# A trunk layer on one core: granule 0 multiplied tile by tile behind each token tile's turns, constants and norm weights loaded right behind the first tile

## The chip, the cores and the metric

The kernel runs on one core of a Trainium2 chip. The core has five engines that run side by side and meet at semaphores: TensorE (matrix products, shown as PE, its weight loads as PEld), VectorE (DVE), ScalarE (ACT), GpSimd (POOL) and SyncE (SP), which here only issues transfers. TensorE writes to eight banks of PSUM; the other data lie in SBUF, 128 partitions wide. The metric is the time of one execution on the device in microseconds, taken as the median of several runs.

## The reference, cut to what matters

One layer of a hybrid decoder trunk over 512 tokens of width 1024, in float32:

```python
h = rms_norm(x, norm1_w)
y = h @ w_in                      # 1024 x 3852, feeds three kinds of heads
x = x + mixer(y) @ w_out          # FoX attention, retention, gated delta rule
h = rms_norm(x, norm2_w)
x = x + hier_moe(h)               # top-1 of 4 groups, top-2 of 8 experts in it, SwiGLU
out = rms_norm(x, final_norm_w)
```

The change touches only the first two lines: the norm of the tokens, `x * rsqrt(mean(x*x) + eps) * norm1_w`, and the first part of the product with `w_in`.

## The kernel before

**Tiles.** The 512 tokens are four token tiles (t = 0 to 3) of 128 rows in `X0`. `w_in` is cut into 15 column groups of 256 or 260 columns, each in two halves of the depth (4 chunks of 128 rows each): these 30 pieces are the granules. Granules 0 and 1 are the two halves of the first group ("zb"), which is of kind "n": the tokens are the rows of the result. `w_out` gives eight further granules.

**Exact products from rounded parts.** A float32 value is split in a high part (rounded to the format that TensorE multiplies fast) and a low part (the rest). Each product is three: high by high, high by low, low by high. For the weights of granule g, SP loads `raw[g % 3]` (line 546), ScalarE writes `whi[g % 2]` (`weight_high`, line 1035), GpSimd writes `wlo[g % 2]` (`weight_low`, line 1306). From granule 2 on, `weight_high(g)` waits until TensorE is done with granule g - 2.

**The front of the program.** For each token tile: ScalarE squares and sums the rows (line 1051) and takes a root (line 1054), VectorE takes the reciprocal (line 1446) and multiplies with the norm weights `n1b` (line 1447, which the wait on `s_n1` ahead of the loop guards). TensorE turns the tile: eight 128x128 transposes against `ident` from the constants, four to a bank, so two banks `("xT", t, 0)` and `("xT", t, 1)` per tile (line 801). ScalarE copies each bank to `hHi` (high part, line 1063), VectorE subtracts it from the bank and writes `hLo` (low part, line 1455), which frees the bank. TensorE's products of a granule of kind "n" are, for each token tile, 4 chunks x 3 terms = 12 matmuls of 260 columns (line 704), so 48 for granule 0.

**Order.** Nothing is scheduled by a program: each engine runs its instructions in the order in which the code writes them, and a wait holds all that stands behind it on that engine. Banks are given out ahead by `tensor_orders`: list `a` goes round banks 0 to 3, list `b` round banks 4 to 7. Before, all turns of all tiles stand ahead of granule 0 on TensorE; on SP the order of the first loads is token tile 0, the constants that stay, tile 1, norm weights, tiles 2 and 3, the weights of granules 0, 1 and 2, the rest of the constants and six small parameters.

Behind the front, TensorE goes through the granules 0 to 29 with further tasks between them, then attention and retention, the product with `w_out`, the router and the experts, whose weights (96 MB) are streamed by SP.

Of the kernel before, what the change touches and what calls it, by code (L numbers as in the profile page):

```python
# [32 lines left out]
P = 128  # L33
# [85 lines left out]
def tensor_orders():  # L119

    a, b = [("par",)] + [("xT", t, i) for t in range(T) for i in range(2)], []
    for g in range(GR_IN):
# [123 lines left out]
def build(nc, consts, x, n1w, w_in, foxb, convw, alog, dtb, gnw, w_out, n2w, rgw, rgb, rew, reb,  # L246
# [13 lines left out]
    with ExitStack() as ctx:  # L260
# [272 lines left out]
        def _(sp):  # L533
            for t in range(T):
                sp.dma_start(X0[:, t, :], x[0, t * P:(t + 1) * P, :]).then_inc(s_x[t], 16)
                if t == 0:
                    sp.dma_start(CT[:, 0:NSTAY], consts[:, 0:NSTAY]).then_inc(s_const, 16)
                if t == 1:
                    sp.dma_start(n1b[:, :], n1w[0:1, :].broadcast_to([P, D])).then_inc(s_n1, 16)

# [8 lines left out]

            for g in range(3):  # L550
                granule(g)
# [117 lines left out]
        def _(pe):  # L669
# [9 lines left out]
            def end(ins, name):  # L679
                ins.then_inc(full[BANK[name][0]], 1)  # L680

            def granule(g):
                pe.wait_ge(wlo_done, g + 1)
                n, at, parts, chunks, _, w, kind = GRANULES[g]
                hi, lo = part(whi[g % 2], g), part(wlo[g % 2], g)
                for b in range(T if kind == "n" else 2):
                    name = ("y", n, b)
                    ps = begin(name) if at == 0 else psum(name)
                    if g == 0:
                        wait_read(pe, ("xT", b, 0))  # L690
                        wait_read(pe, ("xT", b, 1))
                    for c, kc in enumerate(chunks):
                        if kind == "n":
                            tk = slice(b * P, (b + 1) * P)
                            o = ps[:, 0:w]
                            terms = ((hHi[:, kc, tk], hi[:, c, :]), (hHi[:, kc, tk], lo[:, c, :]),
                                     (hLo[:, kc, tk], hi[:, c, :]))
                        else:
                            ch = slice(b * P, (b + 1) * P)
                            o = ps[:, :]  # L700
                            terms = ((hi[:, c, ch], hHi[:, kc, :]), (hi[:, c, ch], hLo[:, kc, :]),
                                     (lo[:, c, ch], hHi[:, kc, :]))
                        for i, (l, r) in enumerate(terms):
                            m = pe.matmul(o, l, r, start=(at == 0 and c == 0 and i == 0),  # L704
                                          stop=(at == parts - 1 and kc == chunks[-1] and i == 2), skip_group_check=True)
                    if at == parts - 1:
                        end(m, name)
                if at < parts - 1:
                    m.then_inc(half_used, 1)
# [87 lines left out]
            end(pe.transpose(begin(name)[:, 0:48], PW48[:, :], ident[0:48, 0:48]), name)  # L797
            for t in range(T):
                pe.wait_ge(xn_done, t + 1)
                for i in range(2):  # L800
                    four(("xT", t, i), lambda c, o: pe.transpose(o, X0[:, t, (4 * i + c) * P:(4 * i + c + 1) * P], ident))
            for g in range(GR_IN):
# [235 lines left out]
        def _(act):  # L1038
# [9 lines left out]
            act.activation(rs[0:1, 0:1], rs[0:1, 0:1], ACT.Sqrt)  # L1048
            for t in range(T):
                act.wait_ge(s_x[t], 16)  # L1050
                link(act.activation(junk[:, :], X0[:, t, :], ACT.Square, accum_out=ssx[:, t:t + 1]))
                if t == 0:
                    act.wait_ge(s_const, 16)
                act.activation(ssx[:, t:t + 1], ssx[:, t:t + 1], ACT.Sqrt, scale=1.0 / D, bias=eps).then_inc(ssx_done, 1)
            weight_high(act, 0)
            weight_high(act, 1)
            wait_full(act, ("par",))
            release(act.activation(PCW[:, :, :].rearrange("p k b -> p (k b)"), pb[BANK[("par",)][0]][:, 0:48], ACT.Copy), ("par",))
            for t in range(T):
                for i in range(2):  # L1060
                    name = ("xT", t, i)
                    wait_full(act, name)
                    act.activation(hHi[:, 4 * i:4 * i + 4, t * P:(t + 1) * P],
                                   psum(name)[:, :].rearrange("p (c n) -> p c n", n=P), ACT.Copy).then_inc(hhi_done, 1)

            def evac(n):
# [359 lines left out]
        def _(dve):  # L1426
# [16 lines left out]
            dve.wait_ge(s_n1, 16)  # L1443
            for t in range(T):
                dve.wait_ge(ssx_done, t + 1)
                link(dve.reciprocal(rx[:, t:t + 1], ssx[:, t:t + 1]))
                dve.scalar_tensor_tensor(out=X0[:, t, :], in0=X0[:, t, :], scalar=rx[:, t:t + 1], in1=n1b[:, :],
                                         op0=ALU.mult, op1=ALU.mult).then_inc(xn_done, 1)
            for t in range(T):
                for i in range(2):  # L1450
# [5 lines left out]
                                          hHi[:, cs, tk].bitcast(F32), ALU.subtract)  # L1456
                    release(j, name)

            def evac(n):
# [469 lines left out]
```

## Time and profile before

| | us |
|---|---|
| median of 3 runs | 659.39 (659.12 to 659.80) |
| the profiled execution, its own time | 661.15 |
| its span (first to last instruction) | 659.3 |
| TensorE busy | 575.4 (87%) |
| VectorE busy | 248.9 (38%) |
| ScalarE busy | 198.1 (30%) |
| GpSimd busy | 173.9 (26%) |
| mean granted TensorE clock | 0.969 of full speed |

The profile is one execution. Its page gives the busy time of each engine, the span in 40 slices, the chain of work that ended last (each step followed back to what released it) and the costliest groups of instructions. L704 is line 704 of the kernel. Matmuls overlap: two that start 0.12 us apart can each be shown as 0.28 us long, so their rate is read from their starts. "Idle before <-releaser" is how long the engine stood ahead of an instruction, and what ended it.

### The profile page before, as it was taken

To read this page: it belongs to the slowest core of one execution; us is meant where nothing else is said; L and a number is where in the kernel's file an instruction comes from. 1 tells how busy PE (TensorE), PEld (TensorE's weight loads), DVE (VectorE), ACT (ScalarE), POOL (GpSimd) and SP (SyncE) were. 2 spreads that over 40 slices of the span, in tenths; PEclk is the share of its full clock that TensorE was granted. 3 is DMA by queue.
4 is the path that set the end of the run, shared out by engine and by line. 5 is a ranking of instruction groups with operands and counts; after the bars stand their busy time and mean duration, and the time that the engine had idled before them with its cause. 6 is when DMAs were issued, how large, how long until landed. Compare 5 with 4: busy or idle time off the path is not lost.

```text
span 659.3 us, 11770 instructions
## 1 busy us (share of the span) xinstructions
PE 575.4 (87%) x4816; PEld 445.5 (68%) x4816; DVE 248.9 (38%) x614; ACT 198.1 (30%) x428; POOL 173.9 (26%) x114
## 2 busy tenths in 40 slices
PE   2999979999998999999789974999999997777782
PEld 1998867799998888768567974566656654444440
DVE  4316433483215621467632135232332332221127
ACT  6345434443323162444421631111211211111113
POOL 1344332272258422400423301012112111111003
PEclk9999999999999999999899995899999999999997
DMA  8566884421221112000069948999999999999984
GB/s 316 161 188 192 47 185 117 131 65 37 63 66 40 59 33 66 1 1 2 0 195 413 390 168 320 406 401 412 421 417 421 419 419 419 420 420 419 421 331 196
DMA packets 51989, 151.62 MB, mean 230 GB/s; under 512 B 12527, under 2 KB 31775, under 8 KB 39392
## 3 DMA queue, kind: packets, MB, share of 16 engines
q1 hardware_dynamic: 47312, 142.69, 59.3%
q0 software_dynamic: 4560, 8.15, 3.3%
q8 instruction: 39, 0.64, 0.4%
q14 instruction: 14, 0.11, 0.1%
q10 hardware_dynamic: 64, 0.02, 0.0%
HBM read 142.70 MB, written 16.27 MB: 241 GB/s over the span
## 4 chain that ended last, share of the span: by engine, by line
PE 56%; SPq 14%; DMA 11%; DVE 7%; issue 5%; POOL 4%; ACT 2%; ACTq 0%; POOLq 0%; DVEq 0%
PE bank L704 25%; PE bank L726 7%; PE bank L979 5%; SPq L603 5%; DMA w<-in_expert_w_dram 4%; PE bank L1014 4%; PE bank L994 4%; SPq L600 4%; DMA raw<-in_w_in_dram 4%; SPq L606 3%; POOL wlo L1306 2%; PE bank L949 2%; PE bank L963 2%; PE bank L860 1%; DMA yt<-yd 1%
## 5 line engine op out<-in xcount | busy, mean ns | idle before, releaser
L1306 POOL TENSOR_TENSOR wlo<-raw,whi 128x1024 fp32r<-128x1024 f32 (+1 forms) x38 | 91.1, 2399 | 179.5 <-ACT whi L1035 179.5
L704 PE MATMUL bank<-whi,hHi 128*128 128x256 f32 (+2 forms) x320 | 96.4, 301 | 8.9 <-DVE hLo L1712 4.9
L704 PE MATMUL bank<-wlo,hHi 128*128 128x256 f32 (+2 forms) x320 | 94.7, 296 | 0.0
L704 PE MATMUL bank<-whi,hLo 128*128 128x256 f32 (+2 forms) x320 | 94.3, 295 | 0.0
L1035 ACT ACTIVATE whi<-raw 128x1024 fp32r<-128x1024 f32 (+1 forms) x38 | 40.3, 1060 | 95.7 <-PE bank L704 86.7
L704 PEld LDWEIGHTS bank<-whi,hHi 128*128 128x128 f32 x320 | 60.9, 190 | 12.0 <-DVE hLo L1712 5.5
L979 PE MATMUL bank<-w,xT 128*64 128x256 f32 x512 | 60.5, 390 | 9.5 <-issue 6.6
L994 PE MATMUL bank<-w,xT 128*64 128x256 f32 x512 | 58.3, 380 | 7.4 <-DMA w<-in_expert_w_dram 7.4
L979 PEld LDWEIGHTS bank<-w,xT 128*64 128x64 f32 x512 | 39.3, 141 | 35.5 <-issue 19.7
L1014 PE MATMUL bank<-w,hidT 128*64 128x512 f32 x256 | 58.5, 598 | 4.3 <-ACT hidT L1283 2.6
L704 PEld LDWEIGHTS bank<-whi,hLo 128*128 128x128 f32 x320 | 60.8, 190 | 1.6
L704 PEld LDWEIGHTS bank<-wlo,hHi 128*128 128x128 f32 x320 | 60.9, 190 | 1.4
L1403 POOL DMA_INDIRECT yd<-oy,dst x15 | 15.2, 1011 | 172.1 <-DVE oy L1850 172.1
L704 PE MATMUL bank<-hHi,whi 128*128 128x512 f32 x128 | 51.9, 406 | 3.7 <-POOL wlo L1306 3.7
L994 PEld LDWEIGHTS bank<-w,xT 128*64 128x64 f32 x512 | 36.2, 137 | 27.4 <-DMA w<-in_expert_w_dram 9.9
L704 PE MATMUL bank<-hHi,wlo 128*128 128x512 f32 x128 | 51.1, 399 | 0.0
L704 PE MATMUL bank<-hLo,whi 128*128 128x512 f32 x128 | 51.0, 399 | 0.0
L1836 DVE SCALAR_TENSOR_TENSOR hid<-bank,slot,sa 128x256 f32<-128x256 f32 x16 | 10.8, 675 | 102.7 <-issue 100.1
L1278 ACT ACTIVATE sa<-bank,slot 128x256 f32<-128x256 f32 x16 | 7.6, 474 | 114.2 <-PE bank L979 114.2
L1014 PEld LDWEIGHTS bank<-w,hidT 128*64 128x64 f32 x256 | 18.2, 136 | 31.6 <-issue 28.2
L1470 DVE SCALAR_TENSOR_TENSOR cacc<-bank,PCW,cacc 128x511 f32<-128x511 f32 (+2 forms) x36 | 26.4, 747 | 28.9 <-ACT cacc L1105 27.7
L704 PEld LDWEIGHTS bank<-hHi,whi 128*128 128x128 f32 x128 | 24.5, 191 | 10.6 <-POOL wlo L1306 4.2
(322 smaller groups left out, 870.7 us busy)
## 6 DMA issues: line engine op xcount, KB each, us to landing
w<-in_expert_w_dram SPq DMA_DIRECT2D x48, 2048.0 KB, 27.9
raw<-in_w_in_dram SPq DMA_DIRECT2D x24, 512.0 KB, 4.3
yd<-zt SPq DMA_DIRECT2D x8, 512.0 KB, 5.2
raw<-in_w_out_dram SPq DMA_DIRECT2D x8, 512.0 KB, 4.0
yt<-yd SPq DMA_DIRECT2D x4, 1024.0 KB, 9.3
raw<-in_w_in_dram SPq DMA_DIRECT2D x6, 520.0 KB, 7.2
X<-in_x_dram SPq DMA_DIRECT2D x4, 512.0 KB, 6.7
x<-in_x_dram SPq DMA_DIRECT2D x4, 512.0 KB, 5.4
```

Of the source, the lines that this page charges most:

```text
L600: sp.dma_start(w1[u % 4][:, :, :], w1v[u]).then_inc(w1_full[u % 4], 16)
L603: sp.dma_start(w3[u % 3][:, :, :], w3v[u]).then_inc(w3_full[u % 3], 16)
L606: sp.dma_start(w2[u % 3][:, :, :], w2v[u]).then_inc(w2_full[u % 3], 16)
L704: m = pe.matmul(o, l, r, start=(at == 0 and c == 0 and i == 0), stop=(at == parts - 1 and kc == chunks[-1] and i == 2), skip_group_check=True)
L726: return pe.matmul(o, l, r, start=True, stop=True)
L979: m = pe.matmul(pb[3][r, 0:FF], xT[:, c, r], w1[u % 4][:, e, c * FF:(c + 1) * FF], start=(c == 0), stop=(c == KC - 1), skip_group_check=True)
L994: m = pe.matmul(pb[7][r, 0:FF], xT[:, c, r], w3[s][:, e, c * FF:(c + 1) * FF], start=(c == 0), stop=(c == KC - 1), skip_group_check=True)
L1014: m = pe.matmul(pb[5 + n][r, :], hidT[:, c, r], w2[s][:, e, c * D + n * 512:c * D + (n + 1) * 512], start=(c == 0), stop=(c == 1), skip_gr ...
L1035: e.activation(part(whi[g % 2], g), part(raw[g % 3], g), ACT.Copy).then_inc(whi_done, 1)
L1306: pool.tensor_tensor(part(wlo[g % 2], g), part(raw[g % 3], g), part(whi[g % 2], g).bitcast(F32), ALU.subtract).then_inc(wlo_done, 1)
L1403: pool.indirect_dma_start(yd.ap()[:, :], bass.IndirectOffsetOnAxis(ap=dst_i[s][:, 0:1].bitcast(U32), axis=0), oy[s][:, :], None, bounds_ch ...
L1470: j = dve.scalar_tensor_tensor(out=a[:, s:S], in0=psum(name)[:, 0:S - s], scalar=PCW[:, 3 - s, blk:blk + 1], in1=a[:, s:S], op0=ALU.mult, ...
```

## The change

SP now loads token tile 0, the constants and the norm weights, the weights of granule 0, then token tiles 1 to 3 and the weights of granules 1 and 2. TensorE turns token tile b inside granule 0, right ahead of that tile's 12 products; the wait for the banks of the turns (`wait_read`) stands ahead of these products as before, and the wait for the low part of granule 0's weights stands ahead of tile 0's products only. The turns move from banks 0 to 3 to banks 4 to 7. ScalarE and VectorE take their steps in an order by tile.

```diff
@@ tensor_orders
-    a, b = [("par",)] + [("xT", t, i) for t in range(T) for i in range(2)], []
+    a, b = [("par",)], [("xT", t, i) for t in range(T) for i in range(2)]
@@ SP
+            tokens(0)
+            sp.dma_start(CT[:, 0:NSTAY], consts[:, 0:NSTAY]).then_inc(s_const, 16)
+            sp.dma_start(n1b[:, :], n1w[0:1, :].broadcast_to([P, D])).then_inc(s_n1, 16)
...
-            for g in range(3):
+            granule(0)
+            for t in range(1, T):
+                tokens(t)
+            for g in (1, 2):
                 granule(g)
@@ TensorE
+            def turn_tokens(t):
+                pe.wait_ge(xn_done, t + 1)
+                for i in range(2):
+                    four(("xT", t, i), lambda c, o: pe.transpose(o, X0[:, t, (4 * i + c) * P:(4 * i + c + 1) * P], ident))
+
             def granule(g):
-                pe.wait_ge(wlo_done, g + 1)
+                if g:
+                    pe.wait_ge(wlo_done, g + 1)
...
                     name = ("y", n, b)
+                    if g == 0:
+                        turn_tokens(b)
+                        for i in range(2):
+                            wait_read(pe, ("xT", b, i))
+                        if b == 0:
+                            pe.wait_ge(wlo_done, 1)
                     ps = begin(name) if at == 0 else psum(name)
-                    if g == 0:
-                        wait_read(pe, ("xT", b, 0))
-                        wait_read(pe, ("xT", b, 1))
...
-            for t in range(T):
-                pe.wait_ge(xn_done, t + 1)
-                for i in range(2):
-                    four(("xT", t, i), lambda c, o: pe.transpose(o, X0[:, t, (4 * i + c) * P:(4 * i + c + 1) * P], ident))
@@ ScalarE
+            squares(0)
+            wait_full(act, ("par",))
+            release(act.activation(PCW[:, :, :].rearrange("p k b -> p (k b)"), pb[BANK[("par",)][0]][:, 0:48], ACT.Copy), ("par",))
+            weight_high(act, 0)
+            high_part(0)
+            squares(1)
+            squares(2)
+            high_part(1)
+            squares(3)
+            weight_high(act, 1)
+            high_part(2)
+            high_part(3)
@@ VectorE
+            normalize(0)
+            token_low(0)
+            normalize(1)
+            normalize(2)
+            token_low(1)
+            normalize(3)
+            token_low(2)
+            token_low(3)
```

On TensorE, at the start of the program, before the change (`CT` holds the constants with `ident`, `X0` the tokens; L801 is a turn, L704 a product):

```order
L797 MATMUL bank0<-CT_49,PW48_77 128x48
L801 MATMUL bank1<-CT_49,X0_65 128x128 x4
L801 MATMUL bank2<-CT_49,X0_65 128x128 x4
L801 MATMUL bank3<-CT_49,X0_65 128x128 x4
L801 MATMUL bank0<-CT_49,X0_65 128x128 x4
L801 MATMUL bank1<-CT_49,X0_65 128x128 x4
L801 MATMUL bank2<-CT_49,X0_65 128x128 x4
L801 MATMUL bank3<-CT_49,X0_65 128x128 x4
L801 MATMUL bank0<-CT_49,X0_65 128x128 x4
L704 MATMUL bank1<-whi0_61,hHi_56 128x260
L704 MATMUL bank1<-wlo0_63,hHi_56 128x260
```

And after it, the last products of tile 0, the turns of tile 1 and the first products of tile 1 (L688 is a turn, L716 a product):

```order
L716 MATMUL bank1<-whi0_61,hHi_56 128x260
L716 MATMUL bank1<-wlo0_63,hHi_56 128x260
L716 MATMUL bank1<-whi0_61,hLo_57 128x260
L688 MATMUL bank6<-CT_49,X0_65 128x128 [waits xn_done]
L688 MATMUL bank6<-CT_49,X0_65 128x128 x3
L688 MATMUL bank7<-CT_49,X0_65 128x128 x4
L716 MATMUL bank2<-whi0_61,hHi_56 128x260 [waits free7,free6]
L716 MATMUL bank2<-wlo0_63,hHi_56 128x260
```

The turns moved from one block ahead of all products to a place between the products of two tiles, and the products behind them wait for both banks of these turns.

On ScalarE, from the first square on, before the change (L1051 and L1054 are the squares and root, L1035 the weights' high part, L1063 the tokens' high part):

```order
L1051 ACTIVATE junk_79,keep_135<-X0_65 128x1024
L1054 ACTIVATE keep_135<-keep_135,CT_49 128x1
L1051 ACTIVATE junk_79,keep_135<-X0_65 128x1024
L1054 ACTIVATE keep_135<-keep_135,CT_49 128x1
L1035 ACTIVATE whi0_61<-raw0_58 128x1040
L1035 ACTIVATE whi1_62<-raw1_59 128x1040
L1058 ACTIVATE PCW_54<-bank0 128x48
L1063 ACTIVATE hHi_56<-bank1 128x4x128
L1063 ACTIVATE hHi_56<-bank2 128x4x128
```

And after it (L1059 and L1062 squares and root, L1043 the weights', L1068 the tokens' high part):

```order
L1073 ACTIVATE PCW_54<-bank0 128x48 [waits full0]
L1043 ACTIVATE whi0_61<-raw0_58 128x1040 [waits raw_full0]
L1068 ACTIVATE hHi_56<-bank4 128x4x128 [waits full4]
L1068 ACTIVATE hHi_56<-bank5 128x4x128 [waits full5]
L1059 ACTIVATE junk_79,keep_135<-X0_65 128x1024 [waits s_x1]
L1062 ACTIVATE keep_135<-keep_135,CT_49 128x1 [waits act_self]
L1059 ACTIVATE junk_79,keep_135<-X0_65 128x1024 [waits s_x2]
L1062 ACTIVATE keep_135<-keep_135,CT_49 128x1 [waits act_self]
L1068 ACTIVATE hHi_56<-bank6 128x4x128 [waits full6]
```

The high part of granule 0's weights and of token tile 0 moved ahead of the squares of tiles 1 to 3.

## Rows read from the trace of the kernel before

**Rows 1.** The page, part 4: shares of the chain that ended last, by engine
```profile
PE 56%; SPq 14%; DMA 11%; DVE 7%; issue 5%; POOL 4%; ACT 2%; ACTq 0%; POOLq 0%; DVEq 0%
```
**Rows 2.** The chain in order of time, 0 to 200 us: start us, us, what
```profile
4.20 10.51 DMA raw<-in_w_in_dram
...
16.42 0.70 DVE hLo L1455
17.12 0.14 issue
17.26 3.65 PE bank L801 x16
20.91 34.59 PE bank L704 x240
...
75.92 16.06 DMA raw<-in_w_in_dram
```
**Rows 3.** SP's issues of the first weights, and that load's time to landing
```profile
3.72 1.84 SPq L546 DMA_DIRECT2D raw<-in_w_in_dram  x3
...
raw<-in_w_in_dram SPq DMA_DIRECT2D x1, 520.0 KB, 9.5
```
**Rows 4.** Timeline of ScalarE and VectorE, 4 to 15 us: start us, us, engine line
```profile
7.26 1.06 ACT L1051 ACTIVATE junk<-X 128x1024 f32<-128x1024 f32 x1 [1.08 <-DMA X<-in_x_dram]
...
9.16 0.16 DVE L1446 RECIPROCAL keep<-keep 128x1 f32<-128x1 f32 x1 [6.52 <-DMA n1b<-in_norm_w_dram]
9.36 1.28 DVE L1447 SCALAR_TENSOR_TENSOR X<-X,keep,n1b 128x1024 f32<-128x1024 f32 x1
...
10.41 1.06 ACT L1051 ACTIVATE junk<-X 128x1024 f32<-128x1024 f32 x1 [1.68 <-DMA X<-in_x_dram]
...
11.80 1.04 ACT L1051 ACTIVATE junk<-X 128x1024 f32<-128x1024 f32 x1
...
13.23 1.07 ACT L1035 ACTIVATE whi<-raw 128x1040 fp32r<-128x1040 f32 x1
```
**Rows 5.** GpSimd's first two low parts: timeline, and durations in ns (min/median/max)
```profile
14.38 5.05 POOL L1306 TENSOR_TENSOR wlo<-raw,whi 128x1040 fp32r<-128x1040 f32 x2 [13.93 <-ACT whi L1035]
...
L1306 POOL TENSOR_TENSOR wlo<-raw,whi x2: 2395/2540/2685, 14.4 to 17.0; 128x1040 fp32r<-128x1040 f32 x2
```
**Rows 6.** Timeline of TensorE: turns of the tokens
```profile
11.60 1.91 PE L801 MATMUL bank<-CT,X 128*128 128x128 f32 x8
```
**Rows 7.** Timeline: the split of one turned bank, on ScalarE and then VectorE
```profile
18.38 0.60 ACT L1063 ACTIVATE hHi<-bank 128x512 fp32r<-128x512 f32 x1 [0.53 <-PE bank L801]
...
19.01 0.69 DVE L1455 TENSOR_TENSOR hLo<-bank,hHi 128x512 fp32r<-128x512 f32 x1
```
**Rows 8.** Timeline of TensorE: early products of granule 0, and granule 1's first (26.87)
```profile
21.14 0.42 PE L704 MATMUL bank<-whi,hLo 128*128 128x260 f32 x1
...
21.35 0.39 PE L704 MATMUL bank<-whi,hHi 128*128 128x260 f32 x1
...
26.75 0.28 PE L704 MATMUL bank<-whi,hLo 128*128 128x260 f32 x1
26.87 0.28 PE L704 MATMUL bank<-whi,hHi 128*128 128x260 f32 x1
```
**Rows 9.** Stretches: length, busy time of each engine, PEclk, DMA share, GB/s
```profile
17.30:20.90 3.60, 3.60 (x17) 3.60 (x18) 3.17 (x6) 2.35 (x5) 2.13 (x1) 1.00 0.99 300
...
408.10:411.70 3.60, 3.60 (x16) 3.22 (x16) 0.54 (x4) 0.00 (x0) 0.28 (x1) 0.50 0.61 182
411.70:413.10 1.40, 0.02 (x1) 0.00 (x0) 1.29 (x2) 1.14 (x4) 0.73 (x1) 0.50 1.02 433
413.20:417.40 4.20, 4.20 (x20) 2.39 (x22) 0.00 (x0) 0.00 (x0) 0.00 (x0) 0.50 1.00 422
417.60:420.00 2.40, 2.40 (x24) 1.70 (x22) 0.01 (x1) 0.47 (x1) 0.00 (x0) 1.00 1.04 437
```
**Rows 10.** Timeline of TensorE: eight turns at the upper level
```profile
79.64 1.04 PE L732 MATMUL bank<-CT,vS 128*128 128x128 f32 x8
```

More of the change, by code:

```diff
@@ L533, in _, with tokens @@
         def _(sp):
-            for t in range(T):
+            def tokens(t):
                 sp.dma_start(X0[:, t, :], x[0, t * P:(t + 1) * P, :]).then_inc(s_x[t], 16)
[L536 to L539, printed above, removed]
+            tokens(0)
+            sp.dma_start(CT[:, 0:NSTAY], consts[:, 0:NSTAY]).then_inc(s_const, 16)
+            sp.dma_start(n1b[:, :], n1w[0:1, :].broadcast_to([P, D])).then_inc(s_n1, 16)
             def granule(g):
@@ L797, in _ @@
             end(pe.transpose(begin(name)[:, 0:48], PW48[:, :], ident[0:48, 0:48]), name)
-            for t in range(T):
-                pe.wait_ge(xn_done, t + 1)
-                for i in range(2):
-                    four(("xT", t, i), lambda c, o: pe.transpose(o, X0[:, t, (4 * i + c) * P:(4 * i + c + 1) * P], ident))
             for g in range(GR_IN):
@@ L1048, in _, with squares @@
             act.activation(rs[0:1, 0:1], rs[0:1, 0:1], ACT.Sqrt)
-            for t in range(T):
+            def squares(t):
                 act.wait_ge(s_x[t], 16)
@@ L1054, in _, with high_part @@
                 act.activation(ssx[:, t:t + 1], ssx[:, t:t + 1], ACT.Sqrt, scale=1.0 / D, bias=eps).then_inc(ssx_done, 1)
[L1055 to L1059, printed above, removed]
+            def high_part(t):
                 for i in range(2):
@@ L1443, in _, with normalize @@
             dve.wait_ge(s_n1, 16)
-            for t in range(T):
+            def normalize(t):
                 dve.wait_ge(ssx_done, t + 1)
@@ L1448, in _, with token_low @@
                                          op0=ALU.mult, op1=ALU.mult).then_inc(xn_done, 1)
-            for t in range(T):
+            def token_low(t):
                 for i in range(2):
```

## The prediction, on record before the changed kernel ran

> **What bounds the kernel now.** I read the shares of the chain first [rows 1]: TensorE carries 56% of the time, and no other engine comes near it. Then the chain itself, in order of time [rows 2]. The reader is to see three things in it. Up to 17.26 us it is the load of the weights and then the last turns of the tokens; from 20.91 us it is products of line 704 without a break, 34.59 us long; and the one long wait on a load, 16.06 us from 75.92, hangs behind work that TensorE released. So what the front of the kernel costs is one number: when the products of granule 0 end and those of granule 1 begin. The first product of granule 1 starts at 26.87 us [rows 8]. I call that time E. Granule 2's high part waits for it, the load of a later granule waits for that, and so on; I find no step behind it that is tied to the start of the program, so a shift of E goes to the end one to one.
>
> Before, the order is: all 32 turns, then all 48 products. The last 16 turns run from 17.26 to 20.91 [rows 2], and tile after tile is split by ScalarE and VectorE beside later turns. The split of the last tile lies beside the products of the earlier ones. TensorE waits for no split once the products run.
>
> **The change, step by step.**
>
> *Loads.* One queue, landing in the order of issue: token tile 0, the constants, tile 1 at 7.26, norm weights at 9.13, tile 2 at 10.4 [rows 4], weights of granule 0 at 3.72 + 9.5 = 13.2 [rows 3]. The bytes are the same, the places change: norm weights now third, so 7.26; weights of granule 0 fourth, so about 9.1; tile 1 fifth, 10.4; tile 2 11.8; tile 3 13.2; granules 1 and 2 as before.
> The Trainium skill, DMA: Bandwidth & Descriptors, "Queues, rings and completion order", says that each DMA engine takes descriptors in the order of the ring, while completion is not strictly first in, first out. By the first half the sum stays as it is; by the second a landing could move by part of a load.
>
> *First tile.* VectorE starts 0.03 after the norm weights (9.13 to 9.16), and its two steps end at 9.36 + 1.28 [rows 4], 1.5 us later; so the normalized tile is there at 8.77 instead of 10.64, and its turns start at 8.83. Eight turns take 1.91 us [rows 6]: 10.74. The high part of the weights takes ScalarE 1.07 [rows 4]: 9.13 to 10.20. The low part on GpSimd follows 0.08 later and takes 2.69 (the first of the two [rows 5]): 12.97. The split of tile 0 ends earlier: two ScalarE steps of 0.60 from 10.2, then VectorE 0.69 [rows 7], about 12.1. So the first product starts at 13.06. Before, the products began at about 20.9 [rows 2]. The head start is 7.8 us, and the question is what is left of it at E.
>
> *The new wait.* TensorE takes its queue in order. The products of tile b wait until VectorE has read both banks of tile b, and behind these products in the queue stand the turns of tile b+1. So nothing is left to run beside the split, and each tile costs a full round trip: turns, split, products. The split after the last turn: ScalarE starts 0.06 later (17.26 + 4 turns to 18.38), VectorE starts 0.63 after ScalarE (18.38, 19.01) and takes 0.69 [rows 7], then 0.14 to TensorE (the chain has 0.14 of issue between VectorE's split and the turns at 17.26 [rows 2]). With the 0.06 that is 0.06 + 0.63 + 0.69 + 0.14, 1.53 us rounded up.
> At the lower of TensorE's two levels (1.2 GHz) the twelve products of a tile come 0.215 apart (21.14, 21.35), at the upper (2.4 GHz) 0.12 apart [rows 8]. Round trip at the lower level: 1.91 + 1.53 + 12 x 0.215 = 6.02 us. At the upper level: eight turns 1.04 [rows 10]; but ScalarE needs 0.60 for each bank, the first of which is full after about 0.6 (half of the turns), so the second split step ends about 1.9 after the first turn; 1.9 + 0.69 + 0.15 + 12 x 0.12 = 4.17 us. Before, a tile cost its turns and its products alone, at the upper level 1.04 + 1.44 = 2.48, since the splits lay beside other work.
> The granted clock shows 1.00 from 17.3 to 20.9 us [rows 9], though products still 0.215 apart at 21.14 and 21.35 say the lower level; I go by the spacing there.
>
> *Sum.* First tile done at 13.06 + 2.58 = 15.64. Then three round trips. All at the lower level: 15.64 + 18.06 = 33.70. All at the upper: 15.64 + 12.51 = 28.15. Before: 26.87. So E moves by +1.3 to +6.8 us, with no gain inside these bounds.
> Which level? Before, TensorE ran with hardly a gap from 17.26 and was still at the lower level at 21.35, 4.1 us later, but not much longer. Later it ran 3.6 us from 408.1, stood 1.4, ran from 413.2, with the clock at 0.50 all along, and rose after 4.2 us of that run [rows 9]. After the change it runs 4.5 us at a time (12 products, 8 turns) and then stands 1.53. So a rise is possible in each of the runs but not sure in any. I take the middle: tiles 1 and 2 at the lower level, tile 3 at the upper: 15.64 + 2 x 6.02 + 4.17 = 31.85, **+5.0 us**.
> The Trainium skill, TensorE: Matmul & The Clock Gate, "Loop structure matters more than you think", calls it good when the matmuls of the next output tile follow at once while VectorE copies the last one out. That speaks against this change, which puts a wait for the copy ahead of each tile's products. By that rule E gets later, the trace's round trip says by how much.
>
> *What is free.* The high part of granule 1 now stands behind the squares of tile 3 on ScalarE and ends near 20.7, its low part near 23.3; granule 1 starts near 32, so it hides. If it did not, TensorE would wait there. Norm step of tile 3 stands behind the split of tile 1 on VectorE and ends near 21.2; its turns come at 25 or later. ScalarE's squares take 1.4 (11.80 to 13.23 [rows 4]) and lie beside TensorE's products. The load of granule 3 may go 4 us earlier, as granule 0's low part ends at 12.97 instead of 17.07; but its high part waits for the end of granule 1's products, so this is worth nothing. The other banks used by the turns (4 to 7 in place of 0 to 3) take waits away that no one was late for.
>
> **The time.** The profiled execution took 661.15 us with a span of 659.3, 1.85 outside of it; with +5.0 it would take 666.2. The median of the runs shown, 659.39, lies 1.8 lower, so the forecast for the median is **664.4 us**.
>
> **Rivals.**
> - *Clock up early.* The level rises in the first run of products, near 17.5, and holds through the gaps. For: that run is 4.5 us long. Against: 3.6 us of run were not enough at 408. Tile 1 then costs 1.91 + 1.53 + 1.44 = 4.88, tiles 2 and 3 4.17 each: 28.9, +2.0: 661.4.
> - *Clock never up in granule 0*, or down again in the gaps. 33.70, and granule 1 starts at the lower level for some 1.7 us, another 0.8: +7.6: 667.0.
> - *Faster: the early start wins.* The weights of granule 0 land by 7.6 instead of 9.1, so the first product starts at 11.5, and the clock is up from it. 11.5 + 1.44 + 12.51 = 25.45, -1.4: 658.0. It decides only where the first product starts before 11.6 at the upper level. Against: TensorE has run 1.9 us before that point, and no load of half a MB landed that early as the fourth.
> - *No difference.* Two half steps, a start near 12.4 and the upper level from tile 0 or 1 on: 26.4 to 28.1, 659 to 660.6. Here the change does what it says, but start and gaps cancel.
>
> **Chances.** Forecast (+3.5 to +6.3) 0.50; clock up early 0.22; never up 0.15; no difference 0.09; faster 0.04. About 0.2%, 1.3 us, is what a measurement of this kernel can tell from no change. From the cases: faster 0.04, same 0.09, slower 0.87. Range 661.0 to 667.2: it takes in the early and most of the late case.
>
> **What would show it.** In the profile after: norm weights landed near 7.3, first product near 13.1 (right or wrong for the loads); four blocks of 12 products with turns between them and a gap of about 1.5 us ahead of the 2nd, 3rd and 4th (the wait); spacing of 0.215 or 0.12 in each block (the level); granule 1 from near 32 us; the same distances behind it, the long wait on a load included. The forecast is wrong if TensorE runs on through the splits, or if granule 1 starts by 27 us; or if the stretch from granule 1 to the end is not as long as before.

## The result, and the profile after

The changed kernel took 662.41 us, median of 20 runs, against 659.14 for the kernel before on the same chips; the ratio is 1.0044, 95% interval 1.0023 to 1.0065. So it is 2.9 us slower (1.5 to 4.3). The ratios and intervals are those on record, and a ratio need not equal the quotient of the two medians, which is 1.0050 here. The same kernel measured once more (12 runs, run 10 below) gave 1.0053 (1.0022 to 1.0083). The forecast was slower, 664.4 with a range of 661.0 to 667.2: the direction holds, and so does the mechanism but for one step, the level of the clock in tiles 1 and 2. The size was put 2 us too high.

The profiled execution after has a span of 661.0 us against 659.3. First the timeline of TensorE in it (start us, us, engine, line, operation, output<-inputs; in brackets the idle time ahead and what ended it); L688 is a turn of a token tile, L716 a product.

```profile
8.50 1.97 PE L688 MATMUL bank<-CT,X 128*128 128x128 f32 x8 [3.02 <-DVE X L1465]
...
12.60 0.56 PE L716 MATMUL bank<-whi,hHi 128*128 128x260 f32 x1 [2.13 <-POOL wlo L1324]
...
14.90 0.42 PE L716 MATMUL bank<-wlo,hHi 128*128 128x260 f32 x1
15.12 0.42 PE L716 MATMUL bank<-whi,hLo 128*128 128x260 f32 x1
15.34 1.26 PE L688 MATMUL bank<-CT,X 128*128 128x128 f32 x8
18.26 0.36 PE L716 MATMUL bank<-whi,hHi 128*128 128x260 f32 x1 [1.66 <-DVE hLo L1474]
...
19.76 1.03 PE L688 MATMUL bank<-CT,X 128*128 128x128 f32 x8
22.46 0.36 PE L716 MATMUL bank<-whi,hHi 128*128 128x260 f32 x1 [1.66 <-DVE hLo L1474]
...
23.97 1.04 PE L688 MATMUL bank<-CT,X 128*128 128x128 f32 x8
26.63 0.36 PE L716 MATMUL bank<-whi,hHi 128*128 128x260 f32 x1 [1.62 <-DVE hLo L1474]
```

The reader is to see four blocks of products and, ahead of the second, third and fourth, an idle time of 1.6 to 1.7 us that VectorE ended. In the kernel before the products ran through; the first of them is this row:

```profile
20.56 0.57 PE L704 MATMUL bank<-whi,hHi 128*128 128x260 f32 x1
```

The 20.91 of [rows 2] is the end of the last turns, which overlap it; from here on I compare starts in the timeline. After the change the blocks begin 4.20 and 4.17 us apart (18.26, 22.46, 26.63), of which 1.44 is products. Tile 0's products are 0.22 apart (14.90, 15.12), so at the lower level; those of the later tiles are 0.12 apart. The rise came in tile 1's turns: its eight took 1.26 us, where tile 0's took 1.97 and tile 2's 1.03.

The chain of waits of the same execution (start us, us, what) tells where these gaps come from; this is one round trip:

```profile
2.12 6.77 DMA raw<-in_w_in_dram
...
8.91 1.08 ACT whi L1043
10.00 0.07 issue
10.07 2.40 POOL wlo L1324
...
15.54 0.63 PE bank L688 x4
16.17 0.02 issue
16.19 0.61 ACT hHi L1068
16.80 0.02 issue
16.82 1.30 DVE hLo L1474 x2
18.12 0.14 issue
18.26 1.67 PE bank L716 x12
19.92 0.45 PE bank L688 x4
```

Before, the chain ran from the last turns straight into the products [rows 2]. Now turn, high part, low part and products stand one behind the other three times. The first line is the load of granule 0's weights, landed at 8.89 instead of 13.2 [rows 3].

I call E the start of granule 1's first product, which is the 49th product in the timeline of each kernel. Before 26.87, after 28.14: the products begin 8.0 us earlier (12.60 instead of 20.56) and yet granule 0's end 1.27 later.

Behind E the sums are nearly alike: 632.5 us to the end before, 632.8 after. The parts are not. These rows are the one long wait on a load in each profile (ScalarE, ahead of the high part of granule 12's weights; before, then after):

```profile
92.00 1.06 ACT L1035 ACTIVATE whi<-raw 128x1024 fp32r<-128x1024 f32 x1 [6.96 <-DMA raw<-in_w_in_dram]
90.81 1.06 ACT L1043 ACTIVATE whi<-raw 128x1024 fp32r<-128x1024 f32 x1 [4.55 <-DMA raw<-in_w_in_dram]
```

The wait is 2.4 us shorter, so this step starts 1.2 earlier after the change although E is later, and from there to the end it takes 570.2 us instead of 567.3. Over the 14 profiles of this document the stretch from E to this step lies between 62.5 and 66.3 us, and the stretch behind it between 565.4 and 571.3. So a pair of profiles can't show that a shift of E goes to the end one to one; only the medians can.

One thing must be known to read the medians: the executions of one kernel spread by 4 to 11 us, and much of that goes with the mean granted clock. The 20 of the changed kernel run from a span of 656.4 at a mean clock of 0.972 to 663.6 at 0.964; within all sets of runs together, 0.001 less goes with 0.5 us more. The lower level of the front is not counted in that figure, as the granted clock reads 1.00 there in every profile, also over tile 0's products of the changed kernel, which ran at the lower level (us, length, busy time of PE, PEld, DVE, ACT and POOL, granted clock, DMA share, GB/s):

```profile
12.60:15.30 2.70, 2.70 (x12) 2.70 (x13) 2.63 (x4) 1.21 (x3) 0.00 (x0) 1.00 1.14 404
```

So the part of the spread that goes with the mean clock arises behind the front. Run 10, which is the same kernel once more, agrees: its profile has E at 28.51 and 629.4 us behind it at a mean clock of 0.972, this one 28.14 and 632.8 at 0.966.

### The profile page after: what moved, and what is told of

Same layout as the page of the kernel before. It is cut to its first block, busy times and chain, and to the rows that moved or that the text cites. A ratio compares the mean times of both kernels' runs of the same rounds, so it can differ in the third digit from the quotient of the medians.

```text
span 661.0 us, 11773 instructions
## 1 busy us (share of the span) xinstructions
PE 575.4 (87%) x4816; PEld 444.6 (67%) x4816; DVE 249.0 (38%) x614; ACT 198.0 (30%) x428; POOL 174.0 (26%) x114
## 3 DMA queue, kind: packets, MB, share of 16 engines
q0 software_dynamic: 4560, 8.15, 3.3%
## 4 chain that ended last, share of the span: by engine, by line
PE 54%; SPq 14%; DMA 10%; DVE 9%; POOL 5%; issue 5%; ACT 2%; ACTq 0%; POOLq 0%; DVEq 0%
PE bank L716 24%; PE bank L738 7%; SPq L606 5%; SPq L603 5%; PE bank L987 5%; DMA w<-in_expert_w_dram 4%; PE bank L1022 4%; PE bank L1002 4%; DMA raw<-in_w_in_dram 3%; SPq L609 3%; POOL wlo L1324 2%; PE bank L957 2%; PE bank L971 1%; PE bank L868 1%; DMA yd<-oy,dst 1%
## 5 line engine op out<-in xcount | busy, mean ns | idle before, releaser
L716 PE MATMUL bank<-whi,hHi 128*128 128x256 f32 (+2 forms) x320 | 97.4, 304 | 17.3 <-DVE hLo L1740 6.2
L716 PE MATMUL bank<-wlo,hHi 128*128 128x256 f32 (+2 forms) x320 | 95.4, 298 | 0.0
L716 PE MATMUL bank<-whi,hLo 128*128 128x256 f32 (+2 forms) x320 | 95.1, 297 | 0.0
L716 PEld LDWEIGHTS bank<-whi,hHi 128*128 128x128 f32 x320 | 61.4, 192 | 21.5 <-DVE hLo L1740 6.8
L1043 ACT ACTIVATE whi<-raw 128x1024 fp32r<-128x1024 f32 (+1 forms) x38 | 40.2, 1059 | 91.3 <-PE bank L716 82.2
L716 PEld LDWEIGHTS bank<-whi,hLo 128*128 128x128 f32 x320 | 61.5, 192 | 1.7
L716 PEld LDWEIGHTS bank<-wlo,hHi 128*128 128x128 f32 x320 | 61.5, 192 | 1.5
L1002 PEld LDWEIGHTS bank<-w,xT 128*64 128x64 f32 x512 | 36.1, 137 | 26.6 <-DMA w<-in_expert_w_dram 9.2
L716 PE MATMUL bank<-hHi,whi 128*128 128x512 f32 x128 | 51.4, 401 | 1.3 <-POOL wlo L1324 1.3
L716 PE MATMUL bank<-hLo,whi 128*128 128x512 f32 x128 | 50.4, 394 | 0.0
L716 PE MATMUL bank<-hHi,wlo 128*128 128x512 f32 x128 | 50.3, 393 | 0.0
L1498 DVE SCALAR_TENSOR_TENSOR cacc<-bank,PCW,cacc 128x511 f32<-128x511 f32 (+2 forms) x36 | 26.4, 747 | 25.0 <-ACT cacc L1123 24.0
L716 PEld LDWEIGHTS bank<-hHi,whi 128*128 128x128 f32 x128 | 24.0, 188 | 8.1 <-POOL wlo L1324 1.8
```

What stands on the lines that cost most here:

```text
L1002: m = pe.matmul(pb[7][r, 0:FF], xT[:, c, r], w3[s][:, e, c * FF:(c + 1) * FF], start=(c == 0), stop=(c == KC - 1), skip_group_check=True)
L1043: e.activation(part(whi[g % 2], g), part(raw[g % 3], g), ACT.Copy).then_inc(whi_done, 1)
L1498: j = dve.scalar_tensor_tensor(out=a[:, s:S], in0=psum(name)[:, 0:S - s], scalar=PCW[:, 3 - s, blk:blk + 1], in1=a[:, s:S], op0=ALU.mult, ...
```

## Experiments

Each kernel was timed in five rounds beside the kernel before. In the summary E and its shift are those of the one profiled execution, and the ratio is that of the timed executions: 20 for the change, 6 for runs 2, 5 and 11, 12 for the others.

| run | what | E, us | shift of E | ratio (95% interval) |
|---|---|---|---|---|
| after | the change | 28.14 | +1.3 | 1.0044 (1.0023 to 1.0065) |
| 1 | loads only | 27.11 | +0.2 | 1.0047 (1.0019 to 1.0075) |
| 2 | order of the engines only | 33.17 | +6.3 | 1.0147 (1.0107 to 1.0187) |
| 3 | turns one tile ahead | 24.96 | -1.9 | 0.9999 (0.9973 to 1.0025) |
| 4 | wait for half the split | 28.13 | +1.3 | 1.0029 (1.0002 to 1.0055) |
| 5 | before, E delayed | 31.77 | +4.9 | 1.0090 (1.0059 to 1.0122) |
| 6 | loads only, again | 27.07 | +0.2 | 1.0032 (1.0004 to 1.0060) |
| 7 | spare turns around tile 0 | 26.86 | 0.0 | 1.0053 (1.0024 to 1.0082) |
| 8 | ahead, half wait, tile 3 early | 24.08 | -2.8 | 0.9958 (0.9930 to 0.9986) |
| 9 | spare turns in the gaps too | 27.23 | +0.4 | 0.9999 (0.9967 to 1.0030) |
| 10 | the change, again | 28.51 | +1.6 | 1.0053 (1.0022 to 1.0083) |
| 11 | run 8, zero writes earlier | 23.61 | -3.3 | 0.9902 (0.9866 to 0.9938) |
| 12 | run 8 with the old loads | 28.22 | +1.4 | 1.0024 (1.0000 to 1.0047) |

The medians and the shifts of E don't fit one to one as they stand: in most rows the time is 1 to 3.5 us above. Part of that is the mean granted clock. If each execution is put at the same mean clock by the 0.5 us per 0.001 from above, I estimate these shifts in time: run 1 +1.0 us, run 2 +7.3, run 3 -1.3, run 4 +1.0, run 5 +5.3, run 6 +1.0, run 7 +2.1, run 8 -2.9, run 9 +0.9, run 10 +2.7, run 11 -5.0, run 12 +2.1, each to about 1 us. All lie within 1.1 us of the shift of E but run 7 (+2.1 against 0.0) and run 11. Whether a kernel itself lowers the clock behind the front, or these executions happened to get a lower one, is not shown.

### Runs 1, 6 and 2: the two halves of the change

Loads only (the kernel before with SP's new order):

```diff
-            for t in range(T):
-                sp.dma_start(X0[:, t, :], ...)      # constants behind t = 0, norm weights behind t = 1
+            tokens(0)
+            sp.dma_start(CT[:, 0:NSTAY], consts[:, 0:NSTAY]).then_inc(s_const, 16)
+            sp.dma_start(n1b[:, :], n1w[0:1, :].broadcast_to([P, D])).then_inc(s_n1, 16)
...
+            granule(0)
+            for t in range(1, T):
+                tokens(t)
```

> Only the order of the first loads is new (token tile 0, constants, norm weights, granule 0, token tiles 1 to 3, granules 1 and 2); all engines keep the order of before, all turns ahead of granule 0. E is the start of granule 1's first product, 26.87 us in the kernel before and 28.14 after the change. Theory W (the round trip of turns, split and products is what costs): tile 3 lands 1.3 us later, so ScalarE's squares end 1.0 to 1.3 later and the last turns with them; E = 27.9 to 28.2, ratio 1.001 to 1.002. Rival L (the late token tiles are what costs): the same loss as the whole change, 1.0044, with E as in the changed kernel or later. Rival C (only the clock level decides): ratio 1.000 with the usual spread.

> The same kernel as in the run with the load order alone, once more, since it measured 3.1 us over the kernel before while its profile has E only 0.2 us later. Theory W: the first measurement lay at the edge of its interval; ratio 1.000 to 1.003. Rival L (late token tiles cost somewhere behind the front): 1.0047 again, with an interval that excludes 1.001.

Order only (the changed kernel with SP's old order, the same diff the other way round):

> Only the order on TensorE, ScalarE and VectorE is new; the loads keep the order of before. Theory W: granule 0's weights land at 13.2 instead of 8.9, so the first product starts near 17.0 instead of 12.6 and each further tile takes a round trip of 4.2 us at the upper level: E = 28.14 + 4.3 = 32.4, ratio against before 1.008 to 1.011. Rival L: without the late token tiles the loss is gone, ratio 1.000 or below. Rival C: 1.004 as the whole change, since the gaps are the same.

Order only is the clearest: 1.0147, with the first product at 17.09, E at 33.17. The late token tiles can't be the reason of the loss, since here they come as early as before and the loss is three times as large. The new order of the engines needs the weights of granule 0 early. It was above what I expected (1.008 to 1.011), and above one to one: +9.7 us (7.1 to 12.3) for +6.3 of E. In its profile tile 1's turns ran at the lower level (eight in 1.91 us at 19.83), which is why E is 33.17 and not 32.4; most of the rest goes with the mean clock, 0.965 in its six executions.

Loads only gave 1.0047 and 1.0032, where E moved by 0.2 us. The first missed what I expected in both (E 27.9 to 28.2, ratio 1.001 to 1.002). The second doesn't decide between its two answers: its interval, 1.0004 to 1.0060, holds 1.001 and 1.0047. In the profile of run 1 the turns start early (8.73) and then wait, since the normalized tiles come later; the last 16 start at 17.71 instead of 17.26 [rows 2]:

```profile
8.73 1.97 PE L804 MATMUL bank<-CT,X 128*128 128x128 f32 x8 [3.08 <-DVE X L1450]
13.18 1.12 PE L804 MATMUL bank<-CT,X 128*128 128x128 f32 x4 [2.48 <-DVE X L1450]
16.41 1.11 PE L804 MATMUL bank<-CT,X 128*128 128x128 f32 x4 [2.11 <-ACT PCW L1061]
17.71 3.64 PE L804 MATMUL bank<-CT,X 128*128 128x128 f32 x16 [0.19 <-DVE hLo L1458]
```

That is a loss of 0.45 us at the turns and 0.24 at E that the profile explains. The medians say 2.1 to 3.1, the lower ends of the intervals 0.3 and 1.2. About half of the rest goes with the mean clock (0.965 and 0.966 against 0.968 before), which leaves +1.0 us for each run, to about 1 us. What makes that, if anything, is open.

### Run 3: turns one tile ahead

```diff
                     if g == 0:
-                        turn_tokens(b)
+                        if b == 0:
+                            turn_tokens(0)
+                        if b == 1:
+                            turn_tokens(1)
+                        if 0 < b < T - 1:
+                            turn_tokens(b + 1)
```

> The changed kernel, with the turns one tile ahead from tile 1 on: turns 0, products 0, turns 1, turns 2, products 1, turns 3, products 2, products 3. So turns of the next tile lie beside the split of this one; only the split after tile 2's turns, and part of the last, can be waited for. Theory W: from 18.3 us the work of TensorE is almost without a gap: E about 24.5 to 25.5, ratio 0.996 to 0.998 against before (2 to 2.5 us less), 3 us less than the change. Rival L: the loads are those of the change, so ratio 1.004. Rival C: fewer gaps, so at the upper level as often as before: 1.000 to 1.004.

The timeline of TensorE (L688 turns, L721 products):

```profile
15.86 2.03 PE L688 MATMUL bank<-CT,X 128*128 128x128 f32 x16
18.69 0.35 PE L721 MATMUL bank<-whi,hHi 128*128 128x260 f32 x1 [0.79 <-DVE hLo L1479]
...
20.64 1.09 PE L688 MATMUL bank<-CT,X 128*128 128x128 f32 x8 [0.29 <-DVE X L1470]
21.98 0.36 PE L721 MATMUL bank<-whi,hHi 128*128 128x260 f32 x1 [0.25 <-DVE hLo L1479]
```

The three gaps of 1.66, 1.66 and 1.62 have become 0.79, 0.29 and 0.25, and E is 3.2 us earlier than after the change. The time fell from 1.0044 to 0.9999. So less waiting gives the time back that the change cost. The median did not fall below the kernel before as expected (0.996 to 0.998, where the interval starts at 0.9973); in this profile ScalarE's long wait on the load of granule 12 is 8.15 us instead of 6.96, so part of the earlier E was spent there.

### Run 4: wait for half the split

Granule 0 uses chunks 0 to 3 alone, which are in the first bank of each tile.

```diff
-                        for i in range(2):
-                            wait_read(pe, ("xT", b, i))
+                        wait_read(pe, ("xT", b, 0))
...
+                    if g == 1:
+                        wait_read(pe, ("xT", b, 1))
```

> The changed kernel, but the products of granule 0, which use only chunks 0 to 3, wait for the first bank of their tile's turns alone; the wait for the second bank stands ahead of granule 1's products of that tile. Theory W: the split of the second bank leaves the round trip, so TensorE stands about 0.4 to 0.9 us for tiles 1 to 3 instead of 1.66: E = 28.14 - 3 x 0.65 = 26.2, ratio 1.000 to 1.002 against before. Rivals L and C: the wait is not the cost, ratio 1.004.

The gaps shrank as they should, yet E stayed at 28.13. The timeline of TensorE (L688 turns, L717 products) tells why:

```profile
15.32 1.91 PE L688 MATMUL bank<-CT,X 128*128 128x128 f32 x8
17.79 0.58 PE L717 MATMUL bank<-whi,hHi 128*128 128x260 f32 x1 [0.56 <-DVE hLo L1475]
20.56 1.56 PE L688 MATMUL bank<-CT,X 128*128 128x128 f32 x8
23.02 0.39 PE L717 MATMUL bank<-whi,hHi 128*128 128x260 f32 x1 [0.91 <-DVE hLo L1475]
24.57 1.04 PE L688 MATMUL bank<-CT,X 128*128 128x128 f32 x8
26.58 0.39 PE L717 MATMUL bank<-whi,hHi 128*128 128x260 f32 x1 [0.97 <-DVE hLo L1475]
```

The gaps add up to 2.44 us instead of 4.94. But eight turns take 1.91 at 15.32 and 1.56 at 20.56, where the changed kernel had 1.26 and 1.03: in this execution tile 1 too ran at the lower level, and that took the 2.5 us back. The code up to tile 1's turns is that of the changed kernel, so one front can run its second tile at either level from one execution to another. The median, 1.0029, lies between the two answers that I had set against each other and decides nothing.

### Run 5: does a shift of E go to the end?

The kernel before, with spare work between granules 0 and 1:

```diff
                 granule(g)
+                if g == 0:
+                    for _ in range(40):
+                        pe.transpose(pb[7][:, 0:P], ident, ident)
```

> The kernel before, with 40 spare turns (128x128, into a bank that is not in use then) on TensorE between granule 0 and granule 1. At the upper level they take about 40 x 0.11 = 4.4 us, so E moves from 26.9 to 31.3 and nothing else in the front changes. Theory one-to-one (a shift of E goes to the end): +4.4 us, ratio 1.0067. Rival absorption (the load of granule 12, which lands between 90.7 and 92.0 us in four kernels with E from 25.0 to 28.1, is not tied to E, and takes part of any shift): +1 to +3 us, ratio 1.0015 to 1.0045, with ScalarE's wait for that load shorter than 6.96 us by what is absorbed.

The spare turns (L806) and the first products of granule 1:

```profile
27.37 0.28 PE L704 MATMUL bank<-whi,hLo 128*128 128x260 f32 x1
27.49 4.53 PE L806 MATMUL bank<-CT 128*128 128x128 f32 x40
31.77 0.37 PE L704 MATMUL bank<-whi,hHi 128*128 128x260 f32 x1
```

E moved by 4.9 us and the time by 5.9 (3.9 to 8.1). The lower end is above all that absorption allowed (3), so absorption is out; the wait of ScalarE for granule 12's load was 6.43 instead of 6.96, so 0.5 us was absorbed there and no more. This tests a shift to later; a shift to earlier is tested by run 8.

### Runs 7 and 9: the clock in the gaps

Spare turns, which compute nothing that is used, keep TensorE busy: 13 ahead of tile 0's turns and 9 behind them (run 7), and 10 more in each of the three later gaps (run 9). In run 9 those behind tile 3's turns write over the bank that holds tile 2's sums of granule 0, so that part of the output is not the reference's; number and sizes of all other instructions are the same.

```diff
+            for _ in range(13):
+                pe.transpose(pb[3][:, 0:P], ident, ident)
...
                         turn_tokens(b)
+                        for _ in range(9 if b == 0 else 0):      # run 9: else 10
+                            pe.transpose(pb[3][:, 0:P], ident, ident)
```

> The changed kernel with 13 spare turns on TensorE ahead of tile 0's turns (5.5 to 8.3 us) and 9 behind them (10.5 to 12.4 us), where it stood idle, so that it has run before the first product. Theory (round trip plus clock level): the level is up by the first product or soon behind it in every execution; E = 12.6 + 1.44 + 3 x 4.2 = 26.6, the median falls from 1.0044 to 0.999 to 1.002 and the spread shrinks. If the level had nothing to do with it: 1.0044 as before. If the spare turns only delay: above 1.0044.

> The kernel of the run with spare turns ahead of and behind tile 0's turns (ratio 1.0053, though its profile has E at 26.6), with 10 spare turns more in each of the three waits for a split, so that TensorE hardly stands still from 5.5 us on. Theory gaps (in executions other than the profiled one the level falls again in the 1.67 us gaps, and that is what keeps the median up): no fall is possible now, E = 26.6 to 27 in every execution, ratio 0.999 to 1.001. Rival (the level in the front is not the reason, something behind the front is): 1.003 to 1.005 again.

Run 7, timeline of TensorE (L813 and L700 spare turns, L688 turns, L718 products):

```profile
5.56 3.03 PE L813 MATMUL bank<-CT 128*128 128x128 f32 x13
8.76 1.84 PE L688 MATMUL bank<-CT,X 128*128 128x128 f32 x8 [0.17 <-DVE X L1469]
10.44 1.15 PE L700 MATMUL bank<-CT 128*128 128x128 f32 x9
12.68 0.36 PE L718 MATMUL bank<-whi,hHi 128*128 128x260 f32 x1 [1.10 <-POOL wlo L1328]
14.19 1.07 PE L688 MATMUL bank<-CT,X 128*128 128x128 f32 x8
16.93 0.36 PE L718 MATMUL bank<-whi,hHi 128*128 128x260 f32 x1 [1.67 <-DVE hLo L1478]
```

The level rose before the first product (nine spare turns in 1.15 us), E was 26.86, equal to the kernel before. And still the median did not move: 1.0053. My expectation of 0.999 to 1.002 failed. In run 9 the gaps ahead of the products of tiles 1 to 3 are down from about 1.66 us to 0.57, 0.57 and 0.53, as in this row:

```profile
17.33 0.36 PE L718 MATMUL bank<-whi,hHi 128*128 128x260 f32 x1 [0.57 <-DVE hLo L1478]
```

Its E is no better (27.23 against 26.86, which the expectation has as 26.6), and yet it has 0.9999, which fits my guess that in other executions the level falls again in the gaps. The runs don't bear the guess out, though. The mean granted clock over the 12 executions is 0.965 for run 7 and 0.968 for run 9, but that difference lies behind the front, where the two kernels do the same; it makes up 1.3 of the 3.6 us between them, and the intervals of the two overlap. And in none of the 14 profiles does the level fall in the front once it is up. Why run 7's median is 3.5 us above the kernel before, with E equal, stays open.

### Run 8: a version without the round trip, and runs 10 to 12

```diff
                     if g == 0:
-                        turn_tokens(b)
-                        for i in range(2):
-                            wait_read(pe, ("xT", b, i))
+                        if b < 2:
+                            turn_tokens(b)
+                        if 0 < b < T - 1:
+                            turn_tokens(b + 1)
+                        wait_read(pe, ("xT", b, 0))
...
+                    if g == 1:
+                        wait_read(pe, ("xT", b, 1))
@@ ScalarE (VectorE likewise: normalize(3) ahead of token_low(1))
             squares(2)
-            high_part(1)
             squares(3)
+            high_part(1)
```

> The changed kernel with three edits: turns of tile 2 ahead of products 1 and turns of tile 3 ahead of products 2, products of granule 0 waiting for the first bank of their tile alone (the second bank's wait stands in granule 1), and the squares and norm of tile 3 ahead of the split of tile 1. Theory W: products 0 from 12.6 to 15.2, turns 1 and 2, products 1 from 18.1, turns 3, products 2, products 3: TensorE has no gap behind 18.1 and E = 23.5 to 24.5, 3 us before the kernel before. One-to-one: ratio 0.995 to 0.996. With absorption at granule 12's load: 0.997 to 0.999. Rival L: 1.004.

The timeline of TensorE (L688 turns, L720 products):

```profile
15.57 3.44 PE L688 MATMUL bank<-CT,X 128*128 128x128 f32 x16
18.77 0.37 PE L720 MATMUL bank<-whi,hHi 128*128 128x260 f32 x1
...
20.31 1.03 PE L688 MATMUL bank<-CT,X 128*128 128x128 f32 x8
21.10 0.37 PE L720 MATMUL bank<-whi,hHi 128*128 128x260 f32 x1
```

No product has an idle time ahead of it behind tile 0 any more; the turns take two tiles in a row while the first is split. E is 24.08, and the kernel is 2.8 us faster than the kernel before (0.9 to 4.6), as one-to-one asked (0.995 to 0.996); the interval also holds the 0.997 to 0.998 of some absorption.

> The changed kernel once more, beside the others on one chip, as the measure for them. Theory W with the first measurement: ratio 1.003 to 1.006.

That gave 1.0053, with E at 28.51.

Run 12 takes run 8's code with the old loads:

> The kernel with turns one tile ahead, the half wait and tile 3's squares early, with the first loads in the old order. Theory: the weights of granule 0 land near 13.2, so the first product starts near 17.0 instead of 12.8, all behind it is the same: E near 27.5 instead of 24.1, ratio 1.000 to 1.003. Rival (late token tiles cost as much as the early weights bring): 0.996 as with the new order.

1.0024 is within what I expected, with the first product at 17.22; E, 28.22, is 0.7 later, and its 16 turns at 19.96 took 3.21 us, mostly at the lower level. So the early weights are worth 4.1 us of E and 4.4 of the time once nothing waits behind them.

Run 11 moves SP's zero writes, which stand in the queue between the slow column writes and the load of granule 12:

```diff
-                if 4 <= g < 12:
-                    sp.dma_start(yd.ap()....[g - 4], zt[:, :]).then_inc(s_zero, 16)
+                if 3 <= g < 11:
+                    sp.dma_start(yd.ap()....[g - 3], zt[:, :]).then_inc(s_zero, 16)
```

> The kernel with turns one tile ahead, the half wait and tile 3's squares early (0.9958), with SP's eight zero writes each one granule earlier, so that none stands between the two slow column writes and the load of granule 12, for which ScalarE waited 4.91 us. If the place of the zero write in the queue costs: the load lands 1 to 2 us earlier, ratio 0.993 to 0.995. If the column writes alone hold the load: 0.996 as before.

SP's queue in run 11 (L565 and L567 the column writes, L546 the loads), where a zero write stood between them before (4.28 us in run 8, 5.07 in the kernel before):

```profile
63.05 0.51 SPq L565 DMA_DIRECT2D cbd<-small  x1
63.60 3.69 SPq L567 DMA_DIRECT2D cbd<-small  x1
68.20 6.77 SPq L546 DMA_DIRECT2D raw<-in_w_in_dram  x2
```

It measured 0.9902 (0.9866 to 0.9938, from 6 runs), better than both kernels and below what I expected (0.993 to 0.995). The profile shows less: the two loads take 6.77 us to issue instead of 3.42, ScalarE's wait for the load is 4.38 instead of 4.91, and E lies 0.5 earlier, as the level rose earlier there (16 turns in 2.03 us instead of 3.44; the first product is no earlier, 12.93 against 12.84). That is 1 us of the 3.7 by which it beat run 8; the intervals of the two touch. That the edit itself is worth more than 1 us is not shown.

## Why the prediction was right, and where it was off

- **Loads.** Norm weights forecast at 7.26, in the profile VectorE starts at 6.96; granule 0's weights forecast at 9.1, landed at 8.89; first product forecast at 13.06, came at 12.60. Right, forecast 0.2 to 0.5 us too late. The head start was put at 7.8 us against the 20.9 of the chain; from first product to first product it is 8.0.
- **The new wait.** Forecast 1.53 us of split after the last turn at the lower level; the one gap with the wait for both banks behind eight turns of 1.91 us, in run 2, is 1.50. At the upper level the forecast's sum has 1.9 + 0.69 + 0.15 - 1.04 = 1.70, measured 1.66, 1.66 and 1.62. Round trip at the upper level forecast 4.17, measured 4.20 and 4.17. Right, and runs 3 and 8 show by taking it away that it is what the early start was lost to.
- **The level.** This is the step that missed. I put tiles 1 and 2 at the lower level, 2 x 6.02. In the profile the level rose during tile 1's turns, and in that of run 10 too; of the +5.0 us, 2 x (6.02 - 4.17) = 3.7 rested on this. From tile to tile (start of the turns to start of the next turns or of granule 1) the profile has 4.42, 4.21 and 4.17 us for forecasts of 6.02, 6.02 and 4.17. With tile 1's turns and products mostly at the upper level, E came to 28.14, just at the lower end of the bounds that I had given (+1.3). The rival *clock up early* (+2.0) comes nearer to the profiled execution than the forecast, and the median (+2.9) is nearer to it too. That the time still lies in the forecast's range is in part luck: the 1.6 us between the shift of E in the profile and that of the median were in no step of the sum. Run 4's profile, with tile 1 at the lower level, shows that both occur.
- **One to one.** Run 5 confirms it within its interval: 4.9 us put in, 5.9 (3.9 to 8.1) come out. Of the signs that I named, "the same distances behind it, the long wait on a load included" did not come: that wait is 4.55 us instead of 6.96, and the stretches behind E vary by more than the shift from one profile to the next.
- **What was not foreseen.** Loads alone measured 2 to 3 us more (runs 1 and 6), of which about 1 is left at equal clock; the forecast gave the later token tiles no cost. And the head start is real: with the round trip gone the kernel is 2.8 us faster than the kernel before (run 8).
- **The rivals.** *The early start wins* needed a first product before 11.6 and did not come. *No difference* asked for a start near 12.4, the upper level from tile 0 or 1 on and E at 26.4 to 28.1; the profile is close to all three (12.60, up in tile 1's turns, 28.14), but its time, 659 to 660.6, is below what was measured (1.5 to 4.3 us slower).

## What to carry to other kernels

An engine that takes its queue in order loses its overlap when a consumer is moved right behind its own producer: ahead of each wait there must stand work that doesn't need what is waited for, here the next tile's turns. When something is started early, count what the end of that block does, not its start: 8.0 us earlier at the front was 1.3 later at the back. And wait only for what the next instructions read: half the bank pairs were waited for one granule too soon.

## What the runs showed of the hardware

- The granted clock reads 1.00 in the front although products are 0.22 apart there (0.12 later), so its mean leaves that stretch out. Ahead of the first rise of the level the spacing of matmuls is the thing to read.
- Turns alone raised the level: in run 7 only transposes had run on TensorE before it went up, which shows at 10.44 us after a start at 5.56.
- The moment of the rise differs between executions of one front: with the same work on TensorE, 16 turns took 3.44 us in run 8's profile and 2.03 in run 11's.
- The same kernel's executions differ by 4 to 11 us of 660, much of it with the mean granted clock behind the front (spans of 656.4 at 0.972, 663.6 at 0.964). So one profile must not be taken for the mean: run 7's E was equal to the kernel before, its median 3.5 us above.
